# Token groups of 4, 4, 3, 3 and 3 tiles in place of four groups of four and a sample tile alone

## What was changed

In both FFNs the sample tile is no longer a group by itself but the last tile of the last group; the two full groups ahead stay and three groups of three follow. The merge takes three groups of three, the sample tile in the third, then two of four. What dealt with a group of one tile goes; the waits for PSUM banks 4 and 5 name the tile that used them last; the mixer's projection weights, the mixer's first load and two merge loads are issued at the new group bounds.

```diff
-FFN_GROUPS = [[0, 1, 2, 3], [4, 5, 6, 7], [16], [8, 9, 10, 11], [12, 13, 14, 15]]
+FFN_GROUPS = [[0, 1, 2, 3], [4, 5, 6, 7], [8, 9, 10], [11, 12, 13], [14, 15, 16]]
 MIX_GROUPS = [[0, 1, 2, 3], [4, 5, 6, 7], [8, 9, 10, 11], [12, 13, 14, 15], [16]]
-MERGE_GROUPS = [[0, 1, 2, 3], [16], [4, 5, 6, 7], [8, 9, 10, 11], [12, 13, 14, 15]]
+MERGE_GROUPS = [[0, 1, 2], [3, 4, 5], [14, 15, 16], [6, 7, 8, 9], [10, 11, 12, 13]]
 def normed_in(groups, gi, i):
-    rest = next_tiles(groups, gi)[2:]
-    return rest if len(groups[gi]) == 1 else rest[i:i + 1]
+    return next_tiles(groups, gi)[2 + i:3 + i]
+def last_in_banks_4_5(gi):
+    return first(FFN_GROUPS, gi) + (3 if len(FFN_GROUPS[gi]) == 4 else 1)
 # pe_ffn
-            elif i == 1 and w == 0 and gi > 0 and len(FFN_GROUPS[gi - 1]) > 1:
+            elif i == 1 and w == 0 and gi > 0:
                 q.wait_ge(*S['hT'].at('m', n0 - 2))
-            elif i == 2 and gi > 0 and len(FFN_GROUPS[gi - 1]) > 1:
-                q.wait_ge(*S['post'].at(w, n0 - 1))
+            elif i == 2 and gi > 0:
+                q.wait_ge(*S['post'].at(w, last_in_banks_4_5(gi - 1)))
...
+            elif i == 0 and gi > 0:
+                q.wait_ge(*S['post'].at(w, n - 1))
...
-            if nt == 1:
-                pe_norm_transposes(q, k, w, normed_in(FFN_GROUPS, gi, 0), nxt)
 # dve_ffn
-            if nt == 1:
-                for m in normed_in(FFN_GROUPS, gi, 0):
-                    dve_evict(q, k, w, m, nxt.index(m), nxt.index(m) % 2)
 # pool_program
-        if n == 13:
+        if n == 14:
             load_projections(q, k)
 # sp_ffn
-        if w == 0 and n == 13:
+        if w == 0 and n == 14:
             sp_group_load(q, k, 0)
 # sp_merge
-        if n == 3:
+        if n == 2:
             sp_merge_load(q, k, 3)
-        if n == 7:
+        if n == 5:
             sp_merge_load(q, k, 4)
```

## The program it belongs to

```python
x = x + 0.5 * rms_norm(swiglu_ffn(rms_norm(x, ffn1_norm_pre), ffn1_w_up, ffn1_w_down), ffn1_norm_post)
m, nk, nv, nc, ns = parallel_mixers(rms_norm(x, mix_norm_pre), w_in, ...)
x = x + rms_norm(m, mix_norm_post)
x = x + 0.5 * rms_norm(swiglu_ffn(rms_norm(x, ffn2_norm_pre), ffn2_w_up, ffn2_w_down), ffn2_norm_post)

def swiglu_ffn(x, w_up, w_down):                 # 1024 -> 2 * 2816 -> 1024
    gate, up = jnp.split(x @ w_up, 2, axis=-1)
    return (jax.nn.silu(gate) * up) @ w_down

# the end of parallel_mixers, here called the merge
merged = jax.nn.sigmoid(ga) * (oa @ w_branch_a) + jax.nn.sigmoid(gb) * (ob @ w_branch_b)
return merged @ w_out, ...
```

## Baseline

| | before |
|---|---|
| median of 3 runs | 2258.55 us (2186.38 to 2301.56) |
| profiled execution, its time | 2183.93 us |
| its span | 2182.4 us, cores from 2173.9 |
| granted TensorE clock, mean by core | 0.928 to 0.937 |
| busy: PE, DVE, ACT, POOL | 86%, 36%, 37%, 19% |
| chain that ended last: PE, DVE, DMA, ACT, issue | 69%, 7%, 7%, 7%, 6% |
| up matmuls L545 and L548, busy | 367.3 and 363.0 us |
| down matmuls L568, busy | 330.6 us |

### One profiled run, no edit

How to read it: one execution, slowest core, us unless ns; L and a number is a source line. 1 busy time by engine, 2 the same in 40 slices (tenths; PEclk the granted TensorE clock), 3 DMA queues, 4 the chain that set the end, 5 groups by cost and what they waited for, 6 DMA issues and landing times.

```text
span 2182.4 us, 38316 instructions; the slowest of 8 cores (2173.9 to 2182.4 us)
## 1 busy us (share of the span) xinstructions
PE 1878.0 (86%) x14255; PEld 1040.6 (48%) x14255; DVE 780.9 (36%) x1413; ACT 801.6 (37%) x1592; POOL 404.7 (19%) x460
## 2 busy tenths in 40 slices
PE   5899969999868789798888953989979699989998
PEld 2344444444325557566567742444434344554443
DVE  2132223232344555545646533222242122232211
ACT  2223243231355465465555520243351322243211
POOL 1010000010222222222233153232332010100101
PEclk9999989999989989899999965999999899999999
DMA  9942051045200000000031084930479320210201
GB/s 184 200 92 68 16 142 49 29 120 104 85 25 23 7 9 28 7 16 7 9 35 17 10 165 140 212 133 30 126 183 192 78 88 1 88 59 29 78 1 58
DMA packets 66012, 160.55 MB, mean 74 GB/s; under 512 B 15395, under 2 KB 33315, under 8 KB 60806
## 3 DMA queue, kind: packets, MB, share of 16 engines
q1 hardware_dynamic: 48886, 107.12, 15.3%
q0 software_dynamic: 16944, 50.97, 14.4%
HBM read 168.37 MB, written 42.65 MB: 97 GB/s over the span
## 4 chain that ended last, share of the span: by engine, by line
PE 69%; DVE 7%; DMA 7%; ACT 7%; issue 6%; POOL 2%; DVEq 0%; SPq 0%; ACTq 0%; another core or an unknown queue 0%; POOLq 0%
PE ps L568 14%; PE ps L545 13%; PE ps L548 13%; PE ps L992 5%; PE ps L642 5%; PE ps L999 3%; PE ps L1030 2%; PE ps L801 2%; DMA Xn<-x_d 2%; DMA Xn<-x_p 1%; PE ps L831 1%; DVE acc L1458 1%; DMA x_d<-Xr 1%; ACT P L1248 1%; PE ps L806 1%
## 5 line engine op out<-in xcount | busy, mean ns | idle before, releaser
L545 PE MATMUL ps<-hT,wup 128*128 128x512 bf16 (+1 forms) x1760 | 367.3, 353 | 45.9 <-DVE actT L1395 33.5
L548 PE MATMUL ps<-hT,wup 128*128 128x512 bf16 (+1 forms) x1760 | 363.0, 350 | 0.0
L568 PE MATMUL ps<-wdn,actT 128*128 128x512 bf16 x1496 | 330.6, 381 | 14.3 <-DVE actT L1395 10.1
L1395 DVE TENSOR_TENSOR actT<-ps,sg 128x512 bf16<-128x512 f32 (+1 forms) x220 | 133.8, 611 | 538.0 <-PE ps L548 424.8
L1738 POOL TENSOR_TENSOR Xr<-Xr,tmp 128x1024 f32<-128x1024 f32 x51 | 119.6, 2344 | 1071.0 <-DVE tmp L1381 1053.6
L1097 ACT ACTIVATE sg<-ps 128x512 bf16<-128x512 f32 (+1 forms) x220 | 116.7, 534 | 433.6 <-PE ps L545 419.4
L545 PEld LDWEIGHTS ps<-hT,wup 128*128 128x128 bf16 x1760 | 162.2, 100 | 216.1 <-issue 54.6
L548 PEld LDWEIGHTS ps<-hT,wup 128*128 128x128 bf16 x1760 | 162.2, 100 | 167.3 <-issue 2.2
L568 PEld LDWEIGHTS ps<-wdn,actT 128*128 128x128 bf16 x1496 | 145.0, 98 | 188.4 <-issue 21.0
L642 PE MATMUL ps<-hB,wfm 128*128 128x512 bf16 (+1 forms) x840 | 183.7, 367 | 18.6 <-ACT acc L1146 7.7
L1080 ACT ACTIVATE junk<-ps 128x512 bf16<-128x512 f32 x102 | 61.0, 598 | 262.8 <-PE ps L568 212.3
(11 more groups left out here) (258 smaller groups left out, 2474.2 us busy)
## 6 DMA issues: line engine op xcount, KB each, us to landing
wup<-w_up POOLq DMA_DIRECT2D x22, 1024.0 KB, 26.1
x_d<-Xr SPq DMA_DIRECT2D x34, 512.0 KB, 3.9
Xr<-x_d SPq DMA_DIRECT2D x34, 512.0 KB, 3.6
Xr<-x_p SPq DMA_DIRECT2D x18, 512.0 KB, 5.8
Xn<-x_d SPq DMA_DIRECT2D x17, 512.0 KB, 4.6
y_p<-Xr SPq DMA_DIRECT2D x16, 512.0 KB, 2.6
Xn<-x_p SPq DMA_DIRECT2D x14, 512.0 KB, 6.3
wdn<-w_down POOLq DMA_DIRECT2D x4, 1536.0 KB, 59.5
```

Of the source, the lines that this page charges most:

```text
L545: x = e.matmul(bank(k, b, T), lhsT=k.wup[:, j, 0, c, :], rhs=k.hT[:, c, 0:T], start=(c == 0), stop=(c == 7))
L548: x = e.matmul(bank(k, b + 1, T), lhsT=k.wup[:, j, 1, c, :], rhs=k.hT[:, c, 0:T], start=(c == 0), stop=(c == 7))
L568: x = e.matmul(bank(k, b + hh), lhsT=k.actT[:, j, i * 128:(i + 1) * 128], rhs=k.wdn[:, j, hh * 512:(hh + 1) * 512], start=(j == 0), stop=( ...
L1395: e.tensor_tensor(out=k.actT[:, j, 0:T], in0=bank(k, (i % 3) * 2 + 1, T), in1=k.sg[i % 2][:, 0:T], op=ALU.mult).then_inc(*S['actT'].by(w, ...
```

## Measured

The kernel now needs 1.7% less time.

| | before | after |
|---|---|---|
| device time, median of 10 runs | 2187.17 us | 2148.75 us |
| ratio of after to before | | 0.9827 (95% interval 0.9815 to 0.9838) |
| profiled execution, its time | 2183.93 us | 2152.19 us |
| its span | 2182.4 us | 2150.7 us |
| PE busy, idle ahead of the up matmuls (L545, now L549) | 1878.0, 45.9 us | 1871.9, 33.1 us |

What follows compares the result with a forecast made beforehand. TensorE was taken to bound the kernel where the change acts. From 2183.93 us, 44 us lost less 9 for entries and exits and 4 for the late load gave 31 saved: 2153 us predicted, range 2135 to 2178.

Steps and rivals of the forecast that it cites:

- the matmul time stays: Regrouped FFNs and merge: full groups run without gaps, near 0.43 us per tile, so regrouping 17 tiles leaves matmul time unchanged.
- idle time and low clock around the single tile: Sample tile's stretches: its units are too short to hide ScalarE, VectorE and the residual add; 44 us lost together.
- 44 us lost around the single tile: Sum of losses read there: about 23 us in first FFN, 7 in second FFN, 14 in merge.
- 9 kept for entries and exits of the new groups: Each FFN and the merge keep an entry and an exit, estimated at 3 us each, 9 in all.
- 4 kept for the late residual load: First FFN: load lands 16.6 us after issue; five three-tile units cover 13 us, so about 4 us of wait stay.
- 31 gained: Whole kernel, net: 44 - 9 - 4 = 31 us, about 1.4%, taken from 2183.93 us.
- FFN 2, 7 lost and 4 gained: Second FFN: a 50 us window against 43 us of matmuls, 7 lost; 3 us stay for entry and exit.
- Merge, 14 lost and 11 gained: Merge's sample-tile stretch: 38.8 us against 24.5 us of units and outputs, 14 lost; 3 us stay for entry and exit.
- FFN 1, 23 lost, 16 gained: First FFN's 60 us window: about 23 us lost; 3 stay for entry and exit, 4 for the late load.
- The feared way to the slower side: First FFN and merge: too little cover, six short groups at 7 us, 42 us, about 2195 us; no separate chance given.
- w_o did not come late: Merge, part of the slower-side fear: first outputs would come before w_o has landed; no separate size or chance given.
- the projection weights under the shorter last FFN group: Last FFN group: 19 us less up-projection, but still longer than the weights' transfer, so nothing was added.

## Looking back

### Why the prediction was right in its size and wrong in parts of its sum

**The main cause.** The kernel lost time wherever the sample tile stood as a group of its own, and the change takes that away in three places. With the merge's groups alone put back the kernel took 0.9888 of the time before, with the whole change 0.9827; by the distances between the first VectorE products of the groups 14.4 us come from FFN 1, 13.8 from the merge and 8.7 from FFN 2. Of these 36.9 us two parts are DMA waits: 6.2 in the merge, for a load that was issued late, and some 3.5 in FFN 1, where longer units cover more of a slow load. The other 27 are the regrouping itself. The matmul time is what it was: eight matmuls take 0.45, 1.30 and 1.73 us for one, three and four tiles, 0.43 to 0.45 a tile, with the up matmuls busy for 367.3 and 363.0 us before and 365.7 and 361.0 after. The step of the prediction that the matmul time stays held, and so did the one that idle time and low clock around the single tile are what can be won, but for the 6.2 us, which lay elsewhere.

**How a single tile loses it.** In FFN 2, where nothing else disturbs, the group of one ran from about 1900.5 to 1940.9 us, 40.4 us for 28.5 us of matmuls and 1.8 us of transposes (four tiles, 0.45 each). Three pieces show in TensorE's timeline (in brackets its idle time ahead of the row):

```profile
1903.94 0.61 PE L545 MATMUL ps<-hT,wup 128*128 128x128 bf16 x8 [1.68 <-DVE tmp L1381]
...
1915.14 1.01 PE L545 MATMUL ps<-hT,wup 128*128 128x128 bf16 x8 [2.10 <-DVE actT L1395]
1915.94 1.06 PE L548 MATMUL ps<-hT,wup 128*128 128x128 bf16 x8
...
1920.16 0.61 PE L545 MATMUL ps<-hT,wup 128*128 128x128 bf16 x8 [0.56 <-DVE actT L1395]
...
1941.03 1.89 PE L545 MATMUL ps<-hT,wup 128*128 128x512 bf16 x8 [2.16 <-DVE hT L1344]
```

First 1.7 us before the third unit, which needs a pair of banks that the last tile's post norm still reads. Then some 4 us in the units, at two detours of ScalarE to the next group's norm: 2.7 us idle, and 1.6 us because the four sets of eight matmuls behind the first wait come every 0.80 to 0.86 us in place of 0.45. Last, two to three us after the down matmuls, where the next group's transposes are evicted with no tile left to hide them. One detour takes 4.1 us (square and read 1.2, a table load of 1.28, the root, a table load of 1.28 back), three units of one tile take 2.7. With a group of two (three units, 5.2 us) FFN 2 took 377.6 us, with groups of three 377.7, with the group of one 386.4. The cost is a step between one and two tiles, not a slope. That the depth of three bank pairs sets the part in the units is borne out by the group of two, which has the same detours and no wait for them; the rest was read from the trace and not tried by itself. In the merge it is the same engine: TensorE waits 2.9 us behind each of the first three output tiles of the group before, while ScalarE loads its tables for the post norm's root and back. The end of such a wait in the chain of waits of the kernel before:

```profile
1420.17 1.28 ACT L1280
...
1422.35 0.61 PE ps L992 x8
1422.96 0.22 PE ps L999 x4
1423.18 5.14 PE ps L1030 x16
```

The Trainium skill, ScalarE: Activation LUTs, section What ACT_TABLE_LOAD costs, states about 1283 ns for the load and 1380 ns of drain, 2.66 us for each switch. The trace agrees with the first (1.28 us). In FFN 2 the next instruction starts 0.01 us behind the load, and the load 0.14 us behind the read ahead of it, so here a switch costs 1.3 to 1.4 us and the measurement decides.

**The terms of the sum.** It had 44 us lost around the single tile, 9 kept for entries and exits of the new groups (3 for each stage), 4 kept for the late residual load, 31 gained; 38 were measured, 36.9 by the distances in the traces. That it came so near is in part luck: FFN 2 gave twice its term, and in the merge a load that the sum did not know stood in for what the new groups gave less than forecast.

- FFN 2, 7 lost and 4 gained: mis-sized, 8.7 were gained. Thirteen tiles of 28.5 us are 371 us; the four groups took 386.4 before and 377.7 after, so 15.5 us of loss became 6.8. The loss was read from one window of 50 us, with the missing matmul records made up by an estimate (7 us, where the group of one alone lost some 10), and then 3 us were taken off for an entry and exit. A distance between two marks needs no count of matmuls and no such estimate.
- Merge, 14 lost and 11 gained: 13.8 were gained, but for a reason that was half missed. Only the sample tile's stretch was read. With the last group's operand load moved alone the merge of the kernel before took 6.2 us less, because that load stood behind the store of the eighth output; so 7.6 us are the new groups' and 6.2 the load's. The 14 us read beside the single tile were there (three waits of 2.9 us and the slow matmuls behind them); mis-sized is what the new groups lose themselves, 3 us in the sum. The first group of three alone takes 36.0 us for 31.2 us of matmuls: it runs into a wait of 1.8 to 5.2 us for GpSimd, which begins its sums only when the second group's operands have landed, and these are three tiles now and not one. The regrouping removes the wait for the late load too, even with the load lines left where they were (fourth group 51.8 us either way).
- FFN 1, 23 lost, 16 gained: 14.4 were gained. Here the late residual load was seen, but 4 us were left for what remains of it and 8.4 were measured: with the cache copies, which run beside that load, moved into the mixer the first group of three fell from 99.6 to 91.2 us. The cover was counted rightly (five units, 13 us); left out was that the wait (2.9 to 7.9 us on the eight cores) also lowers the clock: behind the slowest core's 7.5 us the transposes take 1.01 us in place of 0.45 and the next sixteen matmuls 4.6 in place of 2.6.

**The rivals.** The feared way to the slower side, too little cover at every boundary of groups of three, came in one of the six, the merge's first group, and cost some 5 us there. In the FFNs such groups run at 88.1, 88.5 and 91.2 us for 85.6 us of matmuls, and the merge's second group of three shows no wait at all. w_o did not come late (landed at 1394.1 us, first used at 1407.0), and the projection weights under the shorter last FFN group show no cost (mixer 786.2 and 786.7 us). That the gain in FFN 1 is mostly the late load being covered falls too: with the copies out of the way in both kernels the regrouping still takes 11.1 us out of FFN 1 and some 35 out of the kernel.

**What stays open.** How the single tile's 10 us in FFN 2 split between bank depth and the norms that all fall on one tile was read from the trace, not tried. That GpSimd's place in its order makes the merge's new wait rests on the program and the trace; no run moved it, nor split it between the larger load and the shorter units. The whole-kernel differences hold 1 to 3 us that the stage marks do not place; the stretch up to the second group of FFN 1, and the first merge group, vary by more than that between cores.

### What to carry to other kernels

A remainder tile should not be a group of its own where units are pipelined over a few buffers: compare the time of all units that can be in flight (here three of 0.9 us) with the longest detour of the engine behind them (here 4.1 us), and spread the tiles until it fits; two tiles were enough for that, three were better where a late DMA had to be covered as well. Even groups have a price of their own: a second group of three tiles has its operands later than one of a single tile, and a first group of three covers less of that than one of four, which cost the merge some 5 us. Read every stage that the regrouping touches, not only the stretch of the odd tile: a load that is issued behind a store of the group before moves with the groups. To size such a loss, take the distance between two marks in neighbouring groups rather than counts of matmuls in a window.

### What the runs showed of the hardware

Two copies from HBM to HBM (960 KB each) beside a load of 512 KB stretched that load from 4.1 to 5.3 us to 13.6 to 17.1 us, on all eight cores; moved into the mixer they cost nothing that can be told from the spread of the cores (mixer 787.5 against 786.2 us in the kernel before, 784.9 against 786.7 in the changed one).

A wait of some microseconds costs more than itself. Over the window with the 12 us wait in the sample tile's group of FFN 1 the granted clock was 0.53, and TensorE was still at its lower level of 1.2 GHz when it came back: its eight transposes took 1.01 us in place of 0.45. Two windows of the kernel before (us, then busy time of PE, PEld, DVE, ACT and POOL, granted clock, DMA share, GB/s):

```profile
290.00:300.00 10.00, 5.00 (x64) 4.85 (x64) 1.51 (x3) 0.28 (x1) 0.24 (x1) 0.83 0.71 181
300.00:310.00 10.00, 1.92 (x19) 1.95 (x20) 1.51 (x5) 4.65 (x8) 2.09 (x1) 0.53 0.56 151
```

In the merge the same shows in the output matmuls beside the single tile: sixteen of them take 5.14 us in place of 3.45 after a wait of 2.9 us, a part of them at the lower level. The Trainium skill, TensorE: Matmul & The Clock Gate, section What's actually happening, has the array at 1.2 GHz when it has been idle and at 2.4 GHz when busy; by that, the trace agrees.
